# Modulation columns beside the first feed-forward: two engines' work given to VectorE in one operation per column group

### What is the reference?

```
mod = (silu(c) @ w_ada + b_ada).reshape(B, 9, 1, D)          # D = 2048, one conditioning vector c

h = modulate(rms_norm(x, g_ffn1), mod[:, 0], mod[:, 1])      # h * (1 + scale) + shift
x = x + 0.5 * mod[:, 2] * swiglu(h, w_ffn1_gu, w_ffn1_down)  # D_FF = 5632

h = modulate(rms_norm(x, g_mix), mod[:, 3], mod[:, 4])
...                                                          # pooling mixer and windowed attention
x = x + mod[:, 5] * (merged @ w_o)

h = modulate(rms_norm(x, g_ffn2), mod[:, 6], mod[:, 7])
x = x + 0.5 * mod[:, 8] * swiglu(h, w_ffn2_gu, w_ffn2_down)
```

### What does the change do?

A micro is now one VectorE operation: `scalar_tensor_tensor` multiplies the weight tile by the scalar and adds the accumulator. The first of a quarter is a `tensor_scalar` and needs no accumulator; the last writes the bf16 copy. Before, ScalarE made the product (L1038) and GpSimd added it (L1785). GpSimd keeps issuing the loads. The slot of a weight tile is now released by VectorE's operation (`acc`) and not by ScalarE's (`prod`). The two product buffers are gone. The places of the micros in the list are the same, behind the VectorE work of their piece and ahead of the down products that follow it.

```diff
@@ pe
             elif kc % 4 == 3:
-                give(tag, "prod", micro)
+                give(tag, "acc", micro)
@@ scalar
-        def ada_at(micro, before, acc, prod):
...
-            if kc % 4 == 0:
-                e.wait_ge(*at(f"slot{s}", tag))
-            if kc >= 3:
-                e.wait_ge(*at("acc", (i, q, kc - 2)))
...
-            e.activation(out=prod[kc % 2] if kc else acc, in_=ring[s][:, 512 * (kc % 4):512 * (kc % 4) + 512].rearrange("p (a b) -> p a b", a=4),
-                         func=AF.Copy, scale=scf[:, kc:kc + 1]).then_inc(*up("prod", micro))
@@ vector, ffn1
                     if what != "d" and i == 3 and j in ADA_LATER:
                         mods(*ADA_LATER[j])
+                    if what != "d" and (j, i) in ADA1:
+                        ada_at(ADA1[j, i])
+
+        def ada_at(micro):
+
+            i, q, kc = micro
+            tag = ("ada", i, q, kc // 4)
+            s = ring_slot.get(tag, 0)
+            tile = ring[s][:, 512 * (kc % 4):512 * (kc % 4) + 512].rearrange("p (a b) -> p a b", a=4)
+            if kc % 4 == 0:
+                e.wait_ge(*at(f"slot{s}", tag))
+            if kc == 0:
+                if ada_before(ADA_F1, micro) is not None:
+                    e.wait_ge(*at("acc", (*ada_before(ADA_F1, micro), 15)))
+                o = e.tensor_scalar(out=acc1, in0=tile, scalar1=scf[:, 0:1], scalar2=None, op0=ALU.mult)
+            else:
+                e.wait_ge(*at("acc", (i, q, kc - 1)))
+                if kc == 15 and ada_before(ADA_F1, micro) is not None:
+                    e.wait_ge(*at("ada", ("ada", *ada_before(ADA_F1, micro))))
+                o = e.scalar_tensor_tensor(out=accb1 if kc == 15 else acc1, in0=tile, scalar=scf[:, kc:kc + 1], in1=acc1,
+                                           op0=ALU.mult, op1=ALU.add)
+            o.then_inc(*up("acc", micro))
@@ gpsimd
-            if kc:
-                e.wait_ge(*at("prod", micro))
...
-                e.tensor_tensor(out=accb if kc == 15 else acc, in0=prod[kc % 2], in1=acc,
-                                op=ALU.add).then_inc(*up("acc", micro))
-            if kc % 4 == 3:
-                load(("rel", ("ada", i, q, kc // 4)))
@@ gpsimd, ffn1
-                    micro = ADA1.get((j, i))
-                    ada_at(micro, ada_before(ADA_F1, micro), acc1, accb1, prod1)
+                    if (j, i) in ADA1 and ADA1[j, i][2] % 4 == 3:
+                        n, q, kc = ADA1[j, i]
+                        load(("rel", ("ada", n, q, kc // 4)))
```

More of the change, by code:

```diff
@@ L213, in build_program @@
     acc1 = sb("acc1", (128, 4, 128), F32)
-    prod1 = [sb(f"prod1{i}", (128, 4, 128), F32) for i in range(2)]
     accb1 = sb("accb1", (128, 4, 128), BF16)
@@ L1023, in norm @@
                 h(k, 1, c)
-        def ada_at(micro, before, acc, prod):
[L1027 to L1031, removed]
-            if kc % 4 == 0:
-                e.wait_ge(*at(f"slot{s}", tag))
-            if kc >= 3:
-                e.wait_ge(*at("acc", (i, q, kc - 2)))
-            elif kc == 0 and before is not None:
-                e.wait_ge(*at("acc", (*before, 15)))
-            e.activation(out=prod[kc % 2] if kc else acc, in_=ring[s][:, 512 * (kc % 4):512 * (kc % 4) + 512].rearrange("p (a b) -> p a b", a=4),
-                         func=AF.Copy, scale=scf[:, kc:kc + 1]).then_inc(*up("prod", micro))
         def ffn1():
@@ L1075, in ffn1 @@
                                      func=AF.Silu).then_inc(*up("sg", ("f1", j, 1, r)))
-                    if what != "d":
-                        micro = ADA1.get((j, i))
-                        ada_at(micro, ada_before(ADA_F1, micro), acc1, prod1)
         def ffn2():
@@ L1873, in build_program @@
              "bz", "const", "gs", "mod_", "mod", "gate02", "gate1", "sq_d", "rs", "nt_d", "h_d", "act", "xd", "qrec", "lden", "sink", "sink_", "qn",
-             "pt_d", "den", "rec", "attn", "pl", "pooled", "gm", "merged", "acc", "prod",
+             "pt_d", "den", "rec", "attn", "pl", "pooled", "gm", "merged", "acc",
              "sq_p", "nt_p", "xp", "pr", "cp", "cb", "ts", "ws", "pr1", "cp1", "cb1", "ts1", "ws1", "pq", "ts2", "ws2", "ldp", "ldt0", "ldt1", "st", "modp", "modc", "ldx0", "ldx1", "ldx2", "ldx3"] + [f"slot{i}" for i in range(NSLOT)]
```

### What does the profiler show before the change?

The page is one execution under the profiler, slowest core; times in us unless marked ns, Lnnn a source line. Parts: engine busy times, 40 slices in busy tenths (PEclk is TensorE's granted clock), DMA queues, the critical chain, the costliest instruction groups (busy, mean ns, idle before and its releaser), DMA issues.

```text
span 2649.1 us, 46992 instructions; the slowest of 8 cores (2644.0 to 2649.1 us)
## 1 busy us (share of the span) xinstructions
PE 2466.3 (93%) x15139; PEld 1385.9 (52%) x15139; DVE 1555.2 (59%) x2625; ACT 807.6 (30%) x1479; POOL 656.4 (25%) x798
## 2 busy tenths in 40 slices
PE   1478999999999999999989999998999999999999
PEld 0256677777777777545544444443444444444444
DVE  0266666666666666453644555326576767768586
ACT  1345244444444443375640000025211112121210
POOL 1148455555555552001110000000000000000000
PEclk9889999999999999999989999998999999999999
DMA  9978677777777776244983444442545454544554
GB/s 214 184 130 139 103 117 120 120 120 120 119 120 120 120 119 109 48 96 84 169 143 64 82 82 72 81 79 44 92 81 95 85 91 80 95 81 80 96 88 152
DMA packets 76555, 280.54 MB, mean 106 GB/s; under 512 B 8608, under 2 KB 9248, under 8 KB 76064
## 3 DMA queue, kind: packets, MB, share of 16 engines
q0 software_dynamic: 71136, 257.46, 59.7%
q1 hardware_dynamic: 5184, 20.07, 2.2%
HBM read 526.53 MB, written 8.39 MB: 202 GB/s over the span
## 4 chain that ended last, share of the span: by engine, by line
PE 86%; DVE 4%; DMA 3%; issue 2%; ACT 2%; another core or an unknown queue 1%; POOL 1%; SPq 0%; DVEq 0%; ACTq 0%; POOLq 0%
PE ps L491 20%; PE ps L644 19%; PE ps L507 11%; PE ps L650 9%; PE ps L918 8%; PE ps L922 4%; PE ps L772 4%; PE ps L477 4%; PE ps L600 2%; DVE xT_s L1330 2%; DMA xT_s<-xT 2%; PE ps L452 1%; DMA ring<-pool_mix 1%; PE ps L634 1%
## 5 line engine op out<-in xcount | busy, mean ns | idle before, releaser
L1330 DVE SCALAR_TENSOR_TENSOR xT_s<-ps,der,xT_s 128x512 f32<-128x512 f32 (+2 forms) x984 | 658.5, 682 | 278.6 <-PE ps L477 109.8
L1785 POOL TENSOR_TENSOR acc<-prod,acc 128x512 f32<-128x512 f32 x280 | 371.1, 1326 | 323.3 <-ACT prod L1038 301.2
L507 PE MATMUL ps<-act,ring 128*128 128x384 bf16 x1728 | 329.9, 326 | 0.4
L491 PE MATMUL ps<-hT,ring 128*128 128x288 bf16 x2064 | 287.6, 287 | 16.6 <-DVE act L1414 14.9
L1038 ACT ACTIVATE prod<-ring,scf 128x512 f32<-128x512 bf16 x300 | 210.7, 714 | 122.1 <-POOL acc L1785 75.5
L491 PEld LDWEIGHTS ps<-hT,ring 128*128 128x128 bf16 x2064 | 199.3, 98 | 86.6 <-issue 29.2
L1376 DVE TENSOR_TENSOR f1h<-f1h,ps 128x288 f32<-128x288 f32 x258 | 115.4, 451 | 208.6 <-PE ps L491 195.8
L918 PE MATMUL ps<-hT,ring 128*128 128x512 bf16 x1024 | 233.0, 381 | 3.0 <-ACT mixedT L1191 3.0
L644 PE MATMUL ps<-hT,ring 128*128 128x512 bf16 x1008 | 233.7, 379 | 0.0
L1772 POOL DMA_DIRECT2D ring<-w_f_gu x176 | 95.8, 545 | 494.1 <-PE ps L644 251.1
L507 PEld LDWEIGHTS ps<-act,ring 128*128 128x128 bf16 x1728 | 167.5, 98 | 88.4 <-issue 1.7
(11 more groups left out here) (184 smaller groups left out, 3265.2 us busy)
## 6 DMA issues: line engine op xcount, KB each, us to landing
ring<-w_f_gu POOLq DMA_DIRECT2D x176, 512.0 KB, 6.7
ring<-w_ada POOLq DMA_DIRECT2D x144, 512.0 KB, 8.1
ring<-w_f_down POOLq DMA_DIRECT2D x88, 512.0 KB, 7.0
xT_s<-xT SPq DMA_DIRECT2D x16, 576.0 KB, 42.4
ring<-w_ga POOLq DMA_DIRECT2D x16, 512.0 KB, 6.2
ring<-w_up POOLq DMA_DIRECT2D x16, 512.0 KB, 6.7
ring<-w_gb POOLq DMA_DIRECT2D x16, 512.0 KB, 7.1
ring<-w_o POOLq DMA_DIRECT2D x16, 512.0 KB, 5.7
```

Source lines behind the costliest of these rows:

```text
L491: o = e.matmul(banks[b][:, 0:288], w[:, kc, :], src[:, kc, 288 * r:288 * r + 288], start=first and kc == 0, stop=kc == 7, skip_group_check ...
L507: o = e.matmul(banks[b][:, 0:384], tile[:, 512 * jj + 128 * (m % 4):512 * jj + 128 * (m % 4) + 128], act[(GD * (t // 4) + jj) % 8][:, b0:b ...
L1330: e.scalar_tensor_tensor(out=xT[:, m, b0:b1], in0=banks[b][:, 0:b1 - b0], scalar=gate_v[gate][:, m:m + 1], in1=xT[:, m, b0:b1], op0=ALU.mu ...
L1785: e.tensor_tensor(out=accb if kc == 15 else acc, in0=prod[kc % 2], in1=acc, op=ALU.add).then_inc(*up("acc", micro))
```

### How long did it take before?

| | |
|---|---|
| time, median of 3 runs | 2654.15 us (2652.76 to 2654.76) |
| the profiled execution: its own time | 2650.65 us |
| the profiled execution: span of the slowest core | 2649.1 us |
| TensorE (PE) busy | 2466.3 us (93%) |
| VectorE (DVE) busy | 1555.2 us (59%) |
| ScalarE (ACT) busy | 807.6 us (30%) |
| GpSimd (POOL) busy | 656.4 us (25%) |
| share of the chain that ended last | PE 86%, DVE 4%, DMA 3% |
| 400 to 700 us, in the feed-forward, of 300 us | PE 294.93, DVE 198.06, ACT 124.13, POOL 168.95 |
| TensorE's granted clock, 400 to 700 us | 1.00 |

### What was expected?

TensorE was taken to bound the feed-forward. 29 us in steps with down products and 10 us in the first seven, less some 7 us, gave +32 us: 2686 us, in 2658 to 2714.

### Faster or slower?

Slower: a run takes 0.77% more time than it did.

The changed kernel takes 2675.01 us (median; 2674.88 to 2675.25), beside 2654.45 us for the kernel before (2652.76 to 2656.19): ratio 1.0077, 95% interval 1.0060 to 1.0095, 20.6 us slower. The forecast was 2686 us, slower, within 2658 to 2714.

A forecast was written before the change was run, and what follows sets the result against it.

The forecast's parts named there:

- TensorE bounds the feed-forward, and freeing ScalarE and GpSimd of time off the path buys nothing directly: Feed-forward: TensorE busy 295 of 300 us; taking 1.33 us of GpSimd and 0.71 us of ScalarE per micro gains nothing directly.
- A multiply-add costs 0.7 us, 0.66 behind another operation: VectorE: each added operation on 512 elements estimated at 0.7 us, from 1.41 us for 1152 elements; eight take 5.3 us.
- Where they stand decides, not VectorE's load: Usual step: eight operations fit VectorE's 7.5 us idle as a sum, but four stand before the act operation, 2.6 us more.
- 0.9 us in each of 32 steps with down products, 29 us: Steps with down products: 2.6 us more, less 1.2 us idle and some 0.5 us of product, delays TensorE's next product.
- 1.2 us had been counted: VectorE's idle time between the weight sum and the act operation that frees TensorE's bank, about 1.2 us, taken as given back.
- The first seven steps cost 10 us: First seven steps: no residual additions, but shorter TensorE time and more micros in four; about 1.5 us each, 10 us.
- GpSimd's hold-up at one operation: Product at L1408, 1.30 us but 0.76 at shortest, thought slowed by GpSimd's adds; some 0.5 us comes back.
- Some 7 us given back elsewhere, by earlier starts: Elsewhere, ScalarE's copies and loads no longer queued behind GpSimd's adds start earlier and give back some 7 us.
- The strongest way to the other side: GpSimd's adds slow more than L1408; without them TensorE's waits vanish, about 2640 us; chance 0.10 for faster by over 0.2%.

### Why was the prediction right, and where its sum was off?

The cause, outright: in each usual step of the first feed-forward four of the eight multiply-adds on VectorE stand ahead of the act operation that frees the PSUM bank of TensorE's next product. They took up VectorE's idle time there and what it got back, and moved that operation: TensorE's wait at the step boundary went from 0.39 to 0.95 us, and 30 usual steps got longer by 0.64 us each, 19.2 of the 20.6 us. With the four multiply-adds of places 9 to 12 issued behind the act operations (three of the four stood ahead of the first one) and nothing else changed, the kernel took 2646.2 us, faster than both.

- **TensorE bounds the feed-forward, and freeing ScalarE and GpSimd of time off the path buys nothing directly.** The bound holds: TensorE's busy time stayed at 2466 us, at a granted clock of 1.00 in the steps. The second half misled. With GpSimd's adds cut to one column the old kernel took 2621.7 us, 34 us less: the adds held up VectorE, which is on the path. That run also shortens the chain of adds that ScalarE's products wait for, and with it 3.7 us of TensorE's waits for ScalarE's copies, so the 34 us are not shown to be the hold-up alone.
- **A multiply-add costs 0.7 us, 0.66 behind another operation.** It took 0.746 us, and 0.66 from start to start. The 1152-element operation of 1.41 us, from which this was estimated, was a good yardstick.
- **Where they stand decides, not VectorE's load.** Shown on both sides. One more such operation in 31 steps cost nothing at the start of the step (2675.1 us), and 20.9 us more of TensorE's waiting ahead of the act operation (read on core 0, at a granted clock of 0.98).
- **0.9 us in each of 32 steps with down products, 29 us.** The right mechanism, mis-sized: 0.64 us in a usual step. The four operations cost 4 x 0.66 = 2.64 us and the stretch grew by 0.56 us; the shorter product gave back 0.53 us (1.29 to 0.76), so the stretch took up about 1.55 us in small idle times, where 1.2 us had been counted. A further 0.05 us of TensorE's time came with the operation at place 12, between the two act operations (the two products took 2.17 us, not 2.12). The 30 usual steps cost 19.2 us, and the two ahead of them, the first with down products, 2.1 us (68.3 to 70.4 us on core 0), where TensorE's waits for residual additions rose from 0.2 to 2.4 us. 29 us became 21.3.
- **The first seven steps cost 10 us.** This step failed. The first of them took 14.8 us on core 0 in both kernels, and the six behind it got shorter by 1.5 us (96.7 to 95.2 us). TensorE's waits for the act operation did grow there, but by 2.9 us (1.5 to 4.4). Its waits for VectorE's joins stayed, at 7.3 and 7.4 us, though VectorE had up to ten multiply-adds more in a step. The prediction allowed for GpSimd's hold-up at one operation, the product of the two halves. In the early steps the same adds also stretched two of the weight sums, to 1.67 and 1.75 us from 0.69, so an early step had 5.22 us in three operations that take 2.14 us without the adds. That these 3 us paid for the multiply-adds is how I read it; no run shows it alone. In such a step of core 5, around 262 us, TensorE's two waits were 1.37 and 0.51 us (1.88) before and 0.65 and 0.75 us (1.40) after.
- **Some 7 us given back elsewhere, by earlier starts.** Partly right: 4.5 us, all in the early steps. Before, ScalarE's copies stood behind products that waited for GpSimd's adds, and TensorE waited 3.7 us for such copies and 0.8 us for GpSimd's last add of a quarter; after, it waits for neither. The 2.9 us above less these 4.5 are about the early steps' 1.5 us. The three sums, 19.2 + 2.1 - 1.5 = 19.8 us, hold all but 0.8 of the 20.6 us, which is not traced; the forecast had 32.
- **The strongest way to the other side, that without the adds VectorE absorbs the micros.** Half true. The hold-up was wider than the one operation, as that sentence feared, but the places kept the gain from being taken. With two of the multiply-adds behind the act operations the kernel took 2649.7 us, with four 2646.2 us.

The trace also bears on a statement of the Trainium skill, SBUF — State Buffer, section "Who interferes with whom": a VectorE instruction with two SBUF inputs contends with a GpSimd instruction that reads SBUF, and whichever was issued first keeps the shared pair while the other blocks. The durations above agree: weight sums of 0.69 us take 1.67 and 1.75 us beside adds, the multiply-add of 0.75 us up to 2.14 us, and the residual addition with an operand in PSUM stays at 0.60 us. So does one operation looked at singly: a weight sum of the kernel before that started at 258.46 us, during adds that ended at 259.65 us, ended at 260.21 us, which is 0.56 us behind them and near its own 0.69 us.

### What carries over to other kernels?

Before moving work onto an engine, find the operation of that engine which the bottleneck waits for, and count the idle time between the last hard wait and that operation, not over the step: here 7.5 us a step was idle, and four operations of 0.66 us still cost time because three or four of them stood on the wrong side. Put such filler work right behind the operation that releases the bottleneck, above all where the engine waits for a transfer anyway. And look for operations of one form whose durations spread (0.76 to 2.20 us here, for the product): what runs on the neighbouring engine beside the long ones is a cost of that engine's work, however idle the page shows it.

### What did the runs show of the hardware?

- GpSimd adds of 128x512 f32 stretched VectorE operations that read two SBUF operands: 0.69 to 1.67 and 1.75 us (weight sums, bf16), 0.76 to 1.80 us and once 2.20 us (product, f32), 0.75 to as much as 2.14 us (multiply-add with a bf16 and an f32 input). Operations with one operand in PSUM stayed at 0.60 and 0.45 us.
- Cutting 280 of the 300 adds to one column was worth 34 us of 2656, though GpSimd was busy for only 25% of the span (56% from 400 to 700 us) and TensorE waited for it directly for 0.8 us at most. Part of the 34 us, at least the 3.7 us of waits for ScalarE's copies, came by way of ScalarE.
